# FFN up and down products by one level of Strassen's scheme, in two phases with the inner rows kept in DRAM

## The chip, the cores and the metric

The kernel runs on one core of one Trainium2 chip. The metric is the device time of one execution in microseconds; of several executions the median is given. A core has five engines that run at the same time, each with a queue of its own that it works off in order: TensorE (PE in the profile; PEld is its weight load), VectorE (DVE), ScalarE (ACT), GpSimd (POOL) and SyncE (SP), which here only issues transfers. They wait for each other by semaphores. SBUF and PSUM are the memories on the chip, DRAM the one beside it.

## The reference, cut to what matters

One layer of a decoder runs over 1040 prompt tokens and 32 sample tokens, 1072 in all. Its first half (projections, sparse attention, a short convolution, gates) is not touched. The second half is a feed-forward network with a causal convolution over three tokens in it:

```python
D_MODEL, D_FF = 1024, 2816
x = x + mixed @ w_o
hn2 = rms_norm(x, norm2)
ua, ub = jnp.split(hn2 @ ffn_up, 2, axis=-1)
ua_c, ffn_new = causal_dwconv(ua, ffn_prev, ffn_conv_w)
x = x + (jax.nn.silu(ua_c) * ub) @ ffn_down
y = rms_norm(x, norm_final)
```

`ffn_up` is 1024 x 5632, `ffn_down` 2816 x 1024, and everything is float32. The kernel holds activations turned, features on the 128 partitions and tokens along the row.

## The kernel before

**A product.** Each operand is split into a high part that TensorE's fast float32 form holds exactly and a low part, the rest: ScalarE makes the high part by a copy into that form, GpSimd (for weights) or VectorE (for x) the low part by a subtraction. `split_product` (L221) then issues three matmuls for each pair of 128x128 weights and token chunk: high by high, high by low, low by high. The tokens, padded to 1074, go in three chunks of 358 columns into three banks of PSUM; with eight banks there are two such accumulators (`core.acc(0)`, `core.acc(1)`).

**The stage around the change.** `mix_and_ffn_stage` (L2263) writes out the queue of every engine by hand. TensorE first makes eight tiles of the gated mix and eight tiles of `mixed @ w_o`; VectorE adds each of those to x (L2783), ScalarE squares it (L2583), VectorE sums the squares, and at the seventh tile the FFN begins. The norm's root is not applied to the operand: x times its gain goes into the products, and the root `rb` of each token multiplies the result when it is taken from PSUM.

**The FFN before.** The 2816 inner features are 22 blocks of 128. A block j has two up products of 72 matmuls each (`project`, eight blocks of x by three chunks by three): gate rows a into accumulator 0, rows b into accumulator 1. VectorE takes a (L2812), runs the convolution (L2826 to L2840), ScalarE applies silu (L2613), VectorE takes b (L2818), GpSimd multiplies (L2710), ScalarE and GpSimd split the result. Two blocks on, `collect` multiplies a pair of blocks with the down weights: for each of the eight output tiles 18 matmuls, which VectorE adds to x (L2848). TensorE's order is two up products, eight down tiles, two up products, and so on, in a loop over ten pairs of blocks and an eleventh pair behind it. The inner rows never leave SBUF. SyncE fetches one 512 KB tile of weights for each product.

**The end.** As the last down tiles are added, ScalarE squares each (L2660) and multiplies the gain in (L2662), VectorE sums the squares (L2777); then come the root, 9 x 8 transposes on TensorE (L2528), a scaling from PSUM by ScalarE and VectorE, and the stores.

Of the kernel before, what the change touches and what calls it, by code (L numbers as in the profile page):

```python
# [31 lines left out]
D = 1024  # L32
# [2229 lines left out]

def mix_and_ffn_stage(nc, core, wm, block, attention):  # L2263
# [12 lines left out]
    EARLY = 5  # L2276
    g2 = At(nc, Map.R2, Map.END)
    g1 = At(nc, Map.R1, Map.W)
    gh, gl = [], []
    for k in range(KB):  # L2280
        at = g2 if k < EARLY else g1
        gh.append(at(f"x_gain_hi{k}", [128, TW], F32R))
        gl.append(at(f"x_gain_lo{k}", [128, TW], F32R))
    sq = g2("x_squared", [128, TW])
    total = g2("squares_total", [128, TW])
    rb = sq

    p = g1("ffn_a", [128, TW + 2])
    ub, u, s, h = (g1(n, [128, TW]) for n in ("ffn_b", "ffn_conv", "ffn_silu", "ffn_inner"))
    hh = [g1(f"ffn_inner_hi{x}", [128, TW], F32R) for x in range(2)]  # L2290
    hl = [g1(f"ffn_inner_lo{x}", [128, TW], F32R) for x in range(2)]
    taps = g1("ffn_taps", [128, 19])
    p6 = g1("ffn_samples", [128, NB, 6])
    states = g1("ffn_states", [128, FB, 18])
    out = nc.alloc_sbuf_tensor_at("ffn_states_out", [18, FF], F32, offset=Map.R1)
    mean, seed = u, s

    last2 = At(nc, Map.R2, Map.R2 + EARLY * 2 * 4320)
    lhh = [last2(f"ffn_last_hi{x}", [128, TW], F32R) for x in range(2)]
    lhl = [last2(f"ffn_last_lo{x}", [128, TW], F32R) for x in range(2)]  # L2300
    rows = [last2(f"y_rows{x}", [128, D]) for x in range(5)]

    freed = At(nc, (Map.C + 4 * CONSTS["cos"][0] + 31) // 32 * 32, Map.C + 4 * CONST_W)
    odd_hi = freed("w_odd_hi", [128, 1024], F32R)
    odd_at = freed.at
    odd_raw = freed("w_odd_raw", [128, 1024])
    odd_lo = nc.alloc_sbuf_tensor_at("w_odd_lo", [128, 1024], F32R, offset=odd_at)
    down_raw, down_hi, down_lo = (core.wr[2], odd_raw), (core.wh[2], odd_hi), (core.wl[2], odd_lo)
    last_raw, last_hi, last_lo = (core.wr[2], core.wr[1]), (core.wh[0], core.wh[1]), (core.wl[0], core.wl[1])

    loads = PA + KB
    pairs = FB // 2
    L = pairs - 1
# [4 lines left out]
    g_hi, g_lo = sem("gain_hi"), sem("gain_lo")  # L2318
    ss_ok, mean_ok, logged, seeded, newton, rb_ok = (
        sem("ss_ok"), sem("mean_ok"), sem("logged"), sem("seeded"), sem("newton"), sem("rb_ok"))  # L2320
    a_in, b_in, d_in = sem("a_in"), sem("b_in"), [sem("d_in_even"), sem("d_in_odd")]
    a_hi, b_hi, d_hi, a_lo, b_lo, d_lo = (sem(n) for n in ("a_hi", "b_hi", "d_hi", "a_lo", "b_lo", "d_lo"))
    up_a, up_b, down, added = sem("up_a"), sem("up_b"), sem("down"), sem("added")
    ua_ok, ub_ok, taps_ok, p6_ok = sem("ua_ok"), sem("ub_ok"), sem("taps_ok"), sem("p6_ok")
    conv, conv_ok, silued, padded = sem("conv"), sem("conv_ok"), sem("silued"), sem("padded")
    h_ok, h_hi, h_lo = sem("h_ok"), sem("h_hi"), sem("h_lo")
# [10 lines left out]

    def ysrc(t):
        return core.flat((6, 0, 2)[t % 3], D, ROWS[t])
# [3 lines left out]
    def _(sp):  # L2343
        def fetch_a(j):
            sp.dma_start(core.wr[0][:].rearrange("p (k m) -> p k m", m=128), by_rows(wup, bass.ds(128 * j, 128)))\
                .then_inc(a_in, 16)

        def fetch_b(j):
            sp.dma_start(core.wr[1][:].rearrange("p (k m) -> p k m", m=128), by_rows(wup, bass.ds(128 * j + FF, 128)))\
                .then_inc(b_in, 16)  # L2350

        def fetch_d(j, odd):
            sp.dma_start(down_raw[odd][:], wdown[bass.ds(128 * j, 128), :]).then_inc(d_in[odd], 16)

        sp.wait_ge(attention.s_valued, attention.sample_values)
        fetch_d(1, 1)
# [9 lines left out]
        assert loads % 3 == 0  # L2366
        sp.wait_ge(wm.lo_done, loads - 2)
# [3 lines left out]
        sp.wait_ge(wm.lo_done, loads)  # L2371
        fetch_d(0, 0)

        def later(p, first=False, last=False):
            sp.wait_ge(a_lo, 2 * p + 1)
            fetch_a(2 * p + 1)
            sp.wait_ge(b_lo, 2 * p + 1)
            fetch_b(2 * p + 1)
            if not last:
                sp.wait_ge(a_lo, 2 * p + 2)  # L2380
                fetch_a(2 * p + 2)
                sp.wait_ge(b_lo, 2 * p + 2)
                fetch_b(2 * p + 2)
            if last:
                sp.wait_ge(b_lo, FB)
                sp.dma_start(last_raw[1][:], wdown[FF - 128:FF, :]).then_inc(d_in[1], 16)
            elif not first:
                sp.wait_ge(down, 8 * p)
                fetch_d(2 * p + 1, 1)
            if not last:  # L2390
                sp.wait_ge(d_lo, 2 * p + 1)
                fetch_d(2 * p + 2, 0)

        later(0, first=True)
# [22 lines left out]
    def _(pe):  # L2417
# [37 lines left out]
        def collect(p, dh, dl, th, tl, free, between=None):  # L2455
# [3 lines left out]
            for d in range(KB):  # L2459
# [8 lines left out]
                if between:  # L2468
                    between(d)
# [484 lines left out]
```

## Time and profile before

| | |
|---|---|
| median of 3 runs | 1930.23 us (1928.53 to 1931.34) |
| span of the profiled execution | 1939.5 us, 28417 instructions |
| TensorE busy | 1798.1 us, 93% |
| VectorE, ScalarE, GpSimd busy | 1067.6, 511.2, 593.9 us |
| granted TensorE clock, mean | 0.960 |

The span is one execution seen by the profiler, from the first to the last instruction; it is 9 us above the median of the runs. Busy times of matmuls overlap, since the next begins before the one before has drained; the distance of two starts says what a matmul takes in a stream. A granted clock of 1.00 is 2.4 GHz, 0.50 is 1.2 GHz.

### The profile page before, as it was taken

To read this page: it belongs to the slowest core of one execution; us is meant where nothing else is said; L and a number is where in the kernel's file an instruction comes from. 1 tells how busy PE (TensorE), PEld (TensorE's weight loads), DVE (VectorE), ACT (ScalarE), POOL (GpSimd) and SP (SyncE) were. 2 spreads that over 40 slices of the span, in tenths; PEclk is the share of its full clock that TensorE was granted. 3 is DMA by queue.
4 is the path that set the end of the run, shared out by engine and by line. 5 is a ranking of instruction groups with operands and counts; after the bars stand their busy time and mean duration, and the time that the engine had idled before them with its cause. 6 is when DMAs were issued, how large, how long until landed. Compare 5 with 4: busy or idle time off the path is not lost.

```text
span 1939.5 us, 28417 instructions
## 1 busy us (share of the span) xinstructions
PE 1798.1 (93%) x11467; PEld 1688.1 (87%) x11467; DVE 1067.6 (55%) x1862; ACT 511.2 (26%) x744; POOL 593.9 (31%) x321
## 2 busy tenths in 40 slices
PE   4958999899999969888789999999999999999997
PEld 4833999899999857665579999999999999999996
DVE  4363757788889878766444345344344333343335
ACT  3242011112111345654532231111111111211115
POOL 1543133222222412122244224333423423433420
PEclk7979999999999979999889999999999999999998
DMA  7232221222221023243555102111111111111102
GB/s 252 60 95 68 55 55 34 61 78 72 89 80 43 26 87 111 86 153 131 165 189 192 44 23 65 44 43 43 43 48 39 54 43 32 54 43 43 33 16 90
DMA packets 130808, 144.59 MB, mean 75 GB/s; under 512 B 15981, under 2 KB 110925, under 8 KB 130309
## 3 DMA queue, kind: packets, MB, share of 16 engines
q1 hardware_dynamic: 113832, 77.56, 13.9%
q0 software_dynamic: 11920, 46.35, 7.2%
q10 hardware_dynamic: 4978, 19.59, 2.7%
q8 instruction: 55, 0.90, 0.2%
q14 instruction: 23, 0.19, 0.0%
HBM read 123.74 MB, written 19.13 MB: 74 GB/s over the span
## 4 chain that ended last, share of the span: by engine, by line
PE 58%; ACT 2%; DVE 1%; issue 1%; DMA 1%; another core or an unknown queue 0%; POOL 0%; DVEq 0%; ACTq 0%; SPq 0%
PE ps L229 48%; PE ps L1888 3%; PE ps L1870 2%; PE ps L1932 2%; PE ps L1854 1%; PE ps L1943 1%; PE ps L1941 1%; PE ps L1969 1%; DVE probs_turned L2154 0%; ACT probs L2076 0%; DMA gathered_kv<-in_cache_v,gather_rows 0%; ACT sample_probs L2038 0%; DVE probs L2225 0%; ACT sample_probs_turned L2048 0%
## 5 line engine op out<-in xcount | busy, mean ns | idle before, releaser
L229 PE MATMUL ps<-act_hi,w_hi 128*128 128x358 f32 (+1 forms) x1080 | 360.8, 334 | 12.2 <-POOL act_lo L464 5.6
L229 PE MATMUL ps<-act_lo,w_hi 128*128 128x358 f32 (+1 forms) x1080 | 354.5, 328 | 0.0
L229 PE MATMUL ps<-act_hi,w_lo 128*128 128x358 f32 (+1 forms) x1080 | 353.6, 327 | 0.0
L229 PE MATMUL ps<-x_gain_lo,w_hi 128*128 128x358 f32 x1056 | 344.8, 327 | 0.0
L229 PE MATMUL ps<-x_gain_hi,w_hi 128*128 128x358 f32 x1056 | 344.6, 326 | 0.0
L229 PE MATMUL ps<-x_gain_hi,w_lo 128*128 128x358 f32 x1056 | 344.4, 326 | 0.0
L551 POOL TENSOR_TENSOR w_lo<-w_raw,w_hi 128x1024 fp32r<-128x1024 f32 (+1 forms) x57 | 138.2, 2425 | 313.8 <-ACT w_hi L546 302.1
L229 PEld LDWEIGHTS ps<-act_hi,w_hi 128*128 128x128 f32 (+1 forms) x1080 | 204.3, 189 | 14.6 <-issue 11.8
L229 PEld LDWEIGHTS ps<-act_lo,w_hi 128*128 128x128 f32 (+1 forms) x1080 | 205.0, 190 | 1.2
L229 PEld LDWEIGHTS ps<-act_hi,w_lo 128*128 128x128 f32 (+1 forms) x1080 | 203.5, 188 | 0.8
L229 PEld LDWEIGHTS ps<-x_gain_lo,w_hi 128*128 128x128 f32 x1056 | 199.3, 189 | 0.2
L229 PEld LDWEIGHTS ps<-x_gain_hi,w_hi 128*128 128x128 f32 x1056 | 198.9, 188 | 0.2
L229 PEld LDWEIGHTS ps<-x_gain_hi,w_lo 128*128 128x128 f32 x1056 | 198.9, 188 | 0.0
L2848 DVE TENSOR_TENSOR xt<-xt,ps 128x1074 f32<-128x1074 f32 x88 | 112.1, 1274 | 143.0 <-PE ps L229 143.0
L1102 DVE TENSOR_SCALAR_CACHE_REDUCE count_junk<-scores,candidate 128x384 uint8<-128x384 f32 (+1 forms) x186 | 163.6, 943 | 0.0
L2812 DVE TENSOR_TENSOR ffn_a<-x_squared,ps 128x1074 f32<-128x1074 f32 x22 | 28.0, 1273 | 217.8 <-PE ps L229 217.8
L2714 POOL TENSOR_TENSOR ffn_inner_lo<-ffn_inner,ffn_inner_hi 128x1074 fp32r<-128x1074 f32 x20 | 50.4, 2522 | 178.4 <-ACT ffn_inner_hi L2617 178.4
L2617 ACT ACTIVATE ffn_inner_hi<-ffn_inner 128x1074 fp32r<-128x1074 f32 x20 | 22.1, 1103 | 253.7 <-PE ps L229 202.1
L2710 POOL TENSOR_TENSOR ffn_inner<-ffn_silu,ffn_b 128x1074 f32<-128x1074 f32 x22 | 55.0, 2502 | 106.1 <-DVE ffn_b L2818 105.9
L546 ACT ACTIVATE w_hi<-w_raw 128x1024 fp32r<-128x1024 f32 (+1 forms) x57 | 59.6, 1046 | 102.5 <-PE ps L229 102.4
L2693 POOL TENSOR_TENSOR w_lo<-w_raw,w_hi 128x1024 fp32r<-128x1024 f32 x22 | 52.9, 2407 | 102.2 <-ACT w_hi L2565 102.2
L2697 POOL TENSOR_TENSOR w_lo<-w_raw,w_hi 128x1024 fp32r<-128x1024 f32 x22 | 53.0, 2407 | 100.5 <-ACT w_hi L2570 100.5
(397 smaller groups left out, 3480.6 us busy)
## 6 DMA issues: line engine op xcount, KB each, us to landing
w_raw<-in_ffn_up SPq DMA_DIRECT2D x44, 512.0 KB, 3.8
w_raw<-in_w_in SPq DMA_DIRECT2D x32, 512.0 KB, 3.8
w_raw<-in_ffn_down SPq DMA_DIRECT2D x12, 512.0 KB, 3.4
w_odd_raw<-in_ffn_down SPq DMA_DIRECT2D x10, 512.0 KB, 3.4
x_save<-xt SPq DMA_DIRECT2D x1, 4296.0 KB, 12.7
mix_b<-row ACTq DMA_DIRECT2D x8, 537.0 KB, 3.5
sig_a<-row ACTq DMA_DIRECT2D x8, 537.0 KB, 2.9
sig_a_in<-sig_a ACTq DMA_DIRECT2D x8, 537.0 KB, 3.8
```

The costliest lines, as they stand in the source:

```text
L229: last = pe.matmul(core.acc(out_set)[0:rows, c, :], w(k), b(k)[:, c * CH:(c + 1) * CH], start=(i == 0 and n == 0), stop=(i == kblocks - 1 ...
L546: act.activation(self.core.wh[slot][:, 0:width], self.core.wr[slot][:, 0:width], ACT.Copy)\
L551: eng.tensor_tensor(self.core.wl[slot][:, 0:width], self.core.wr[slot][:, 0:width], self.core.wh[slot][:, 0:width].bitcast(F32), ALU.subtr ...
L1102: ins = self.dve.tensor_scalar(hd.junk[x % 2][:, 0:part.shape[1]], part, value(i), None, ALU.is_ge, ALU.add, accum_out=hd.count[:, i:i + 1])
L1870: last = pe.matmul(core.flat(first_bank(s, v), NK[qb], n)[:, a:a + width], mine, ks[0][p, a:a + width], start=(x == 0), stop=(x == 2))
L1888: last = pe.matmul(core.flat(5, NKV * n).rearrange("p (v n) -> p v n", v=NKV), a[0:rows, k, :], b[0:rows, k, :, :], start=(k == 0 and x == 0),
L1932: last = pe.transpose(core.flat(6 + b4 % 2, 512)[:, 128 * s:128 * s + 128], got[slot][:, half(r, s)], ident)
L2693: pool.tensor_tensor(core.wl[0][:], core.wr[0][:], core.wh[0][:].bitcast(F32), ALU.subtract).then_inc(a_lo, 1)
L2697: pool.tensor_tensor(core.wl[1][:], core.wr[1][:], core.wh[1][:].bitcast(F32), ALU.subtract).then_inc(b_lo, 1)
L2710: pool.tensor_tensor(h[:], s[:], ub[:], ALU.mult).then_inc(h_ok, 1)
L2714: pool.tensor_tensor(dst[:], h[:], src[:].bitcast(F32), ALU.subtract).then_inc(h_lo, 1)
L2848: dve.tensor_tensor(x, x, core.acc(d % 2), ALU.add).then_inc(added, 1)
```

## The change

One level of Strassen's scheme (in Winograd's form) is put on the FFN's two products. The weights are seen as 2x2 blocks, the activations as two halves of the features by two halves of the 1072 tokens (`N1`, `N2`, 536 each). Seven products of half size, `P1` to `P7`, take the place of eight; some of their operands are sums of blocks, of weights as well as of activations, and the results are sums of products. Products that are added are accumulated in the same place of PSUM, four places of two banks; each half goes in two chunks of 268 columns.

Since up and down both need all four blocks at once, the FFN is now two phases. In the up phase step j makes gate rows a and rows b of inner block j at once (the two row halves of the weights are a and b). Its 168 matmuls are seven products of 24. Weight sums are made by VectorE (`weight_sums`), each of the seven weight operands is split by ScalarE (`hi_w`) and GpSimd (`lo_w`), and the results are put together by ScalarE copies of P1 and P5 and additions on VectorE (`cross`, `join`, `c11`, `c12`, `c21`) and GpSimd (`c22`, and `scale_b`, which applies the root). Convolution, silu and the product `inner` work in one buffer `u`, which SyncE stores to DRAM. x is scaled in place and used as scratch, so it is saved to DRAM first and read back behind the phase. In the down phase a step q takes two pairs of output tiles and two (in the last of six rounds one) pairs of inner blocks, f and f + 11, read back from DRAM; it has seven products of 12 (last round 6) matmuls, each taken from PSUM by an addition into x or into a sum `du`. The operands of the next round are prepared meanwhile (`raw_h`, `hi_h`, `lo_h`), one pair of blocks in two q; the 24 q are written out without a loop.

The diff, cut to the order of the queues:

```diff
+UP = ("P1", "P5", "P2", "P3", "P7", "P6", "P4")
+DOWN = ("P1", "P5", "P7", "P6", "P2", "P3", "P4")
+PLACE_OF = {"P1": 0, "P2": 0, "P5": 1, "P3": 1, "P7": 2, "P4": 2, "P6": 3}
+def fast_product(pe, core, name, kblocks, wh, wl, bh, bl, before=None):
...
+        for c in range(2):
+            cols = slice(c * QTR, (c + 1) * QTR)
+            for n, (w, b) in enumerate(((wh, bh), (wh, bl), (wl, bh))):
+                last = pe.matmul(out[:, c, :], w(k), b(k)[:, cols],
...
     @block.tensor
-            project(0, up_a)
...
-            project(1, up_b)
-            collect(p_ - 1, down_hi, down_lo, hh, hl, lambda d: pe.wait_ge((ua_ok, ub_ok)[d], 2 * p_ + 1))
...
+        up(0, 2, lambda k: pe.wait_ge(o_lo["P2"], k + 1))
+        sum_squares()
...
+        pe.wait_ge(mean_ok, 3)
+        pe.wait_ge(o_lo["P7"], 4)
+        up(0, 4)
...
+        with pe.Fori(1, FB) as j:
+            pe.wait_ge(c11_ok, j)
+            up(j, 0)
+            pe.wait_ge(c12_ok, j)
+            up(j, 1)
+            pe.wait_ge(e1_ok, j + 1)
+            up(j, 2)
+            pe.wait_ge(e5_ok, j + 1)
+            up(j, 3)
+            pe.wait_ge(c21_ok, j)
+            up(j, 4)
+            pe.wait_ge(u2_ok, j)
+            up(j, 5)
+            pe.wait_ge(x_ok, j + 1)
+            up(j, 6)
...
     @block.scalar
+        def up_step(j, following=True):
+            next_hi(j, 6)
+            copy_1(j)
+            if following:
+                next_hi(j + 1, 0)
+            copy_5(j)
+            silu(j - 1)
+            if following:
+                for i in range(1, 6):
+                    next_hi(j + 1, i)
...
+        copy_1(FB - 1)
+        for name in ("P1", "P5"):
+            for g in range(2):
+                hi_h(g, name)
+        copy_5(FB - 1)
+        silu(FB - 2)
...
     @block.gpsimd
+        def up_step(j):
+            lo_w(j, 6)
+            c22(j - 1)
+            scale_b(j - 1)
+            lo_w(j + 1, 0)
+            inner(j - 1)
+            for i in range(1, 6):
+                lo_w(j + 1, i)
...
     @block.vector
+        turns(2, 1)
+        lo_x(3, 1)
+        lo_x(3, 2)
+        lo_x(2, 3)
+        turns(1, 2)
+        lo_x(3, 3)
+        add_up(KB - 1)
+        turns(3, 3)
+        turns(0, 4)
+        lo_turn(4, 3, 3)
+        lo_turn(4, 0, 4)
...
+        def up_step(j):
+            c21(j - 1)
+            convolve(j - 1)
+            fetch_taps(j)
+            weight_sums(j + 1)
+            c11(j)
+            cross(j)
+            join(j)
+            c12(j)
...
+        for name in ("P5", "P7", "P6"):
+            for g in range(2):
+                raw_h(g, name)
+        c11(FB - 1)
+        d_weight_sums(0)
+        for g in range(2):
+            raw_h(g, "P4")
+        for g in range(2):
+            lo_h(g, "P7")
+        cross(FB - 1)
...
+        c21(FB - 1)
+        convolve(FB - 1)
...
+            for n in range(7):
+                evict(q, n)
+                if n == 3 and q + 1 < QS:
+                    d_weight_sums(q + 1)
+                for name in coming.get(n, ()):
+                    (lo_h if second else raw_h)(g, name)
+            tail = q - (QS - DPAIRS)
+            if tail >= 1:
+                add_y(2 * tail - 2)
+                add_y(2 * tail - 1)
```

`turns(k)` makes three operand sums of one block of x, one out of the other; `lo_x` and `lo_turn` are low parts of operands. `evict(q, n)` is the addition that takes product n of step q from PSUM, in the last round with a second addition (of `du`) for three of the seven.

## Rows read from the trace of the kernel before

**Rows 1.** The page's head.

```profile
span 1939.5 us, 28417 instructions
```

**Rows 2.** The chain that ended last, in order: start us, us, what.

```profile
1136.99 1.21 PE ps L2436 x4
...
1140.27 727.33 PE ps L229 x4437
```

**Rows 3.** Timeline of PE around 717 us: start us, us, engine line op.

```profile
717.26 0.29 PE L1888 MATMUL ps<-probs_turned_hi,v_lo 128*128 128x256 f32 x1
...
718.33 0.28 PE L1888 MATMUL ps<-probs_turned_hi,v_lo 128*128 128x256 f32 x1
```

**Rows 4.** Groups of VectorE, shapes apart: busy us, mean ns of one.

```profile
L2159 DVE TENSOR_TENSOR probs_turned_lo<-probs_turned,probs_turned_hi 128x512 fp32r<-128x512 f32 x48 | 32.8, 683 | 0.5 <-ACT probs_turned_hi L2008 0.5
...
L2159 DVE TENSOR_TENSOR probs_turned_lo<-probs_turned,probs_turned_hi 128x256 fp32r<-128x256 f32 x8 | 3.4, 420 | 1.5 <-ACT probs_turned_hi L2008 1.5
...
L2777 DVE TENSOR_TENSOR squares_total<-squares_total,x_squared 128x1074 f32<-128x1074 f32 x7 | 8.9, 1273 | 1.2 <-ACT x_squared L2660 1.2
```

**Rows 5.** Groups of GpSimd, shapes apart.

```profile
L551 POOL TENSOR_TENSOR w_lo<-w_raw,w_hi 128x544 fp32r<-128x544 f32 x1 | 1.3, 1330 | 2.0 <-ACT w_hi L546 2.0
...
L2710 POOL TENSOR_TENSOR ffn_inner<-ffn_silu,ffn_b 128x1074 f32<-128x1074 f32 x22 | 55.0, 2502 | 106.1 <-DVE ffn_b L2818 105.9 <-POOL ffn_last_lo L2714 0.2
L2693 POOL TENSOR_TENSOR w_lo<-w_raw,w_hi 128x1024 fp32r<-128x1024 f32 x21 | 50.5, 2403 | 90.5 <-ACT w_hi L2565 90.5
```

**Rows 6.** Groups of ScalarE, shapes apart.

```profile
L2613 ACT ACTIVATE ffn_silu<-ffn_conv 128x1074 f32<-128x1074 f32 x22 | 24.3, 1102 | 155.1 <-DVE ffn_conv L2840 155.1
```

**Rows 7.** Timelines of VectorE and GpSimd around 1030 us.

```profile
1028.98 3.04 DVE L2763 TENSOR_TENSOR act_lo<-mixed,act_hi 128x1074 fp32r<-128x1074 f32 x1
...
1028.48 2.40 POOL L551 TENSOR_TENSOR w_lo<-w_raw,w_hi 128x1024 fp32r<-128x1024 f32 x1 [3.02 <-ACT w_hi L546]
1030.84 3.58 POOL L2678 TENSOR_TENSOR mixed<-gated,mix_b_in 128x1074 f32<-128x1074 f32 x1
```

**Rows 8.** The same around 1167 us.

```profile
1167.25 2.43 DVE L2827 COPY ffn_samples<-ffn_a 128x32 f32<-128x32 f32 x1
...
1167.22 2.42 POOL L2701 TENSOR_TENSOR w_odd_lo<-w_odd_raw,w_odd_hi 128x1024 fp32r<-128x1024 f32 x1
```

**Rows 9.** The same around 1557 us.

```profile
1557.83 1.28 DVE L2848 TENSOR_TENSOR xt<-xt,ps 128x1074 f32<-128x1074 f32 x1 [1.67 <-PE ps L229]
...
1556.29 2.50 POOL L2710 TENSOR_TENSOR ffn_inner<-ffn_silu,ffn_b 128x1074 f32<-128x1074 f32 x1 [9.63 <-DVE ffn_b L2818]
```

**Rows 10.** Timeline of VectorE, one convolution from its second copy on.

```profile
1522.98 0.17 DVE L2827 COPY ffn_samples<-ffn_a 128x32 f32<-128x32 f32 x1
...
1523.21 0.75 DVE L2834 TENSOR_SCALAR ffn_conv<-ffn_a,ffn_taps 128x1040 f32<-128x1040 f32 x1
1523.88 0.23 DVE L2835 TENSOR_SCALAR ffn_conv<-ffn_samples,ffn_taps 128x32 f32<-128x32 f32 x1
...
1526.87 0.24 DVE L2840 SCALAR_TENSOR_TENSOR ffn_conv<-ffn_samples,ffn_taps,ffn_conv 128x32 f32<-128x32 f32 x1
```

**Rows 11.** Timeline of VectorE, the last tile of `mixed @ w_o`.

```profile
1128.18 1.27 DVE L2783 TENSOR_TENSOR xt<-xt,ps 128x1074 f32<-128x1074 f32 x1 [8.13 <-PE ps L229]
```

**Rows 12.** Timeline of VectorE, the last sum of squares.

```profile
1915.02 1.28 DVE L2777 TENSOR_TENSOR squares_total<-squares_total,x_squared 128x1074 f32<-128x1074 f32 x1 [1.23 <-ACT x_squared L2660]
```

**Rows 13.** PE's timeline behind an idle stretch; windows (busy us of each engine, granted clock).

```profile
984.51 0.67 PE L229 MATMUL ps<-attention_hi,w_hi 128*128 128x358 f32 x1 [2.83 <-DVE attention_lo L2254]
...
987.36 0.33 PE L229 MATMUL ps<-attention_hi,w_hi 128*128 128x358 f32 x1
985.00:987.00 2.00, 2.00 (x8) 2.00 (x8) 0.00 (x0) 0.00 (x0) 2.00 (x2) 0.50 1.01 395
885.00:890.00 5.00, 3.79 (x29) 2.30 (x28) 2.59 (x5) 1.45 (x5) 0.00 (x0) 1.00 0.00 0
```

**Rows 14.** DMA issues by line: KB each, median us to landing.

```profile
w_raw<-in_ffn_up SPq DMA_DIRECT2D x44, 512.0 KB, 3.8
```

More of the change, by code:

```diff
@@ new lines, in lo_h @@
+        def lo_h(g, name):
+            t = tile_of(g, DOWN.index(name))
+            pool.wait_ge(o_hi[name], KB // 2 + g + 1)
+            src = opr[t][:] if name == "P5" else \
+                {"P1": staged(g)[0][:, N1], "P2": staged(g)[1][:, N1], "P3": staged(g)[1][:, N2]}[name]
+            pool.tensor_tensor(opl[t][:], src, oph[t][:].bitcast(F32), ALU.subtract).then_inc(o_lo[name], 1)
+        lo_w(FB - 1, 6)
+        c22(FB - 2)
+        scale_b(FB - 2)
+        for name in ("P1", "P5"):
+            for g in range(2):
+                lo_h(g, name)
@@ new lines, in _ @@
+        inner(FB - 2)
+        lo_d(0, 0)
+        lo_d(0, 1)
+        for name in ("P2", "P3"):
+            for g in range(2):
+                lo_h(g, name)
+        for n in range(2, 7):
+            lo_d(0, n)
+        c22(FB - 1)
+        scale_b(FB - 1)
+        for q in range(QS):
+            g, second = next_pairs(q)
+            for n in range(7):
+                if q + 1 < QS:
+                    lo_d(q + 1, n)
+                if q == 0 and n == 1:
+                    inner(FB - 1)
+                if g is not None and n in (4, 5):
+                    lo_h(g, (("P1", "P5"), ("P2", "P3"))[second][n - 4])
@@ L2794, in _, with cross, c11 @@
                 .then_inc(mean_ok, 1)
+        for x, k in enumerate(TURN_ORDER):
+            lo_turn(6, k, x + 1)
+        def cross(j):
+            dve.wait_ge(prod, 7 * j + 5)
+            dve.wait_ge(e5_ok, j + 1)
+            if not isinstance(j, int) or j:
+                dve.wait_ge(c22_ok, j)
+            else:
+                dve.wait_ge(kept_b, 16)
+            dve.tensor_tensor(two(x75[:]), two(e5[:]), place_of(core, "P7"), ALU.add).then_inc(x_ok, 1)
+        def c11(j):
+            dve.wait_ge(prod, 7 * j + 3)
+            dve.tensor_tensor(two(p[:, 2:2 + HALF]), two(rb[:, N1]), place_of(core, "P2"), ALU.mult).then_inc(c11_ok, 1)
@@ L2795, in _, with c21 @@
+        def c21(j):
+            dve.wait_ge(prod, 7 * j + 7)
+            if not isinstance(j, int) or j:
+                dve.wait_ge(h_ok, j)
+            dve.tensor_tensor(two(ub[:, N1]), two(u2[:]), place_of(core, "P4"), ALU.add).then_inc(c21_ok, 1)
+        cross(0)
         dve.wait_ge(seeded, 1)
@@ new lines, in lo_h @@
+        def lo_h(g, name):
+            t = tile_of(g, DOWN.index(name))
+            dve.wait_ge(o_hi[name], KB // 2 + g + 1)
+            dve.wait_ge(o_raw["P4"], KB // 2 + g + 1)
+            dve.tensor_tensor(opl[t][:], opr[t][:], oph[t][:].bitcast(F32), ALU.subtract).then_inc(o_lo[name], 1)
+        fetch_taps(0)
+        c11(0)
+        join(0)
+        c12(0)
+        weight_sums(1)
+        def up_step(j):
[7 more added lines that the diff above has]
+            c12(j)
@@ new lines, in _ @@
+        up_step(1)
+        with dve.Fori(2, FB - 1) as j:
+            up_step(j)
+        c21(FB - 2)
+        convolve(FB - 2)
+        fetch_taps(FB - 1)
+        for name in ("P5", "P7", "P6"):
+            for g in range(2):
+                raw_h(g, name)
+        c11(FB - 1)
+        d_weight_sums(0)
+        for g in range(2):
+            raw_h(g, "P4")
+        for g in range(2):
+            lo_h(g, "P7")
+        cross(FB - 1)
+        for g in range(2):
+            lo_h(g, "P6")
```

919 lines of the change are left out of this document (577 added, 342 removed).

## The prediction, made before the changed kernel had run

> **What bounds the kernel now.** I read the span first [rows 1], then the chain that ended last, in order of time [rows 2], then the groups of each engine with their shapes apart, and last the timelines of VectorE and GpSimd side by side, since the change gives work to both. The chain shows what bounds: from 1140.27 us on it is one stretch of 4437 matmuls of the FFN on TensorE, 727.33 us without a break: 163.9 ns from one matmul of 358 columns to the next. The FFN has 44 x 72 = 3168 up and 11 x 144 = 1584 down matmuls, 4752 in all, and 4752 x 0.1639 = 778.9 us. It lies between the end of the last output-projection product, where VectorE adds it at 1128.2 [rows 11], and the last sum of squares, which ends at 1916.3 [rows 12]: 788.1 us. The 23.2 us behind that (root, turned rows, stores) are not touched. So TensorE is the bound here, and the other engines wait for it: the up part of one block of 128 inner rows costs 144 x 0.1639 = 23.6 us, the down part of two blocks as much.
>
> **Fewer columns.** The change makes 22 x 168 = 3696 up and 11 x 168 = 1848 down matmuls of 268 columns. No row has that width. The nearest has 256 columns with the same 128x128 weights: nine steps from 717.26 to 718.33, 118.9 ns each [rows 3]. On the line from there to 163.9 ns at 358, 268 columns take 124.2 ns (bounds: 118.9, and 0.749 x 163.9 = 122.7 or, with the whole gap of 12 columns at 1.2 GHz, 128.9). Sum: 5544 x 0.1242 = 688.6 us. TensorE alone would gain 90.3 us, an up step would take 20.9 us (seven products of 2.98) and a down step q 10.4 us. The Trainium skill (TensorE: Matmul & The Clock Gate, Back-to-back issue gap) puts the step at N/2.4 + 2.5 ns. That would be 151.7 ns at 358, where the trace has 163.9, and 114.2 at 268; by it the sum would be some 55 us less. The rows decide.
>
> **The new work, and the port it shares.** An eighth of the products is bought with additions. GpSimd and VectorE share something: at 1028.48 GpSimd begins a subtraction of 2.40 us; VectorE's subtraction of two SBUF tiles, begun at 1028.98, takes 3.04 instead of 1.27; GpSimd's next, from 1030.84, takes 3.58 instead of 2.50 [rows 7]. They ran one after the other: 2.4 + 1.2 + 2.4. Even a copy of 32 elements waits for a whole GpSimd instruction, 2.43 instead of 0.17 us, and GpSimd's next gets in before VectorE's next [rows 8]. With one input from PSUM there is no wait: 1.28 us in the midst of a GpSimd instruction [rows 9]. The Trainium skill (SBUF — State Buffer, Who interferes with whom) says it as an exclusive lock, held for the whole instruction, against VectorE instructions with two SBUF inputs or in a 2-port mode; the rows agree. So in the new loop GpSimd's work and VectorE's SBUF work add up.
>
> Durations: GpSimd 1.33 at 544 and 2.40 at 1024 [rows 5], hence 1.26 for the 512 columns of a weight, 1.31 for 536, 0.69 for 256; back to back they lose 0.04 [rows 7]. VectorE 0.68 at 512, 0.42 at 256, 1.27 at 1074 [rows 4], hence 0.71 at 536 and 0.29 at 128; without a wait between them the next begins 0.08 sooner [rows 10].
>
> **An up step (20 of them in the steady loop).** GpSimd's queue is lo_w 6, c22, scale_b, lo_w 0, inner, lo_w 1 to 5. VectorE's is c21, convolve, taps, four weight sums, c11, cross, join, c12. GpSimd is still at lo_w 5 of the step before when convolve begins; its four small copies are let in one by one behind lo_w 5, lo_w 6, c22 and scale_b, and its first long instruction behind lo_w 0. Then GpSimd stands, since inner needs silu, which needs convolve. The loop closes on itself: GpSimd's ten instructions, 7 x 1.22 + 1.27 + 2 x 2.46 = 14.7; VectorE instructions that go between (two sums, c12's product) 3 x 0.62 = 1.8; the copies 0.3; the rest of convolve 3.9 [rows 10]; from its end to inner 1.6 (silu 1.10 [rows 6] and the rest of the second sum). Sum 22.3 us against 20.9 of TensorE. The wait shows at P4: its operand sum cross stands behind inner and lo_w 1 in the port. Below TensorE's 20.9 it cannot go; if the other two sums lose a turn as well, it is 23.2. I take 22.3: 446 us for 20 steps. The two weight tiles of a step take 3.8 us each from issue to landing [rows 14] and are issued as soon as lo_w 5 and lo_w 6 have let their buffers go, 8 us before the sums need them; the store of a block of inner rows has most of a step. At nothing, hidden behind the products; a tile that came late would add its 3.8.
>
> **The start (step 0).** VectorE does operand and weight sums before it adds the last output tile, so x is whole at 1134.5, not 1129.5: the last lo_x and the four weight sums come at that time, in turns with GpSimd's first lo_w. Behind that stand, before the norm's mean lets P7 begin: 12 turns, 4 lo_x and 2 lo_turn at 0.68, add_up 1.27, 3 means at 0.6, 15.3 us of its own; GpSimd has three lo_w and six lo_op to put between, 3 x 1.22 + 6 x 1.27 = 11.3 us. P7 begins at 1134.5 + 15.3 + 11.3 = 1161.1, where TensorE could be at it by 1142 (four products, and 1.8 for the sums of squares, of which two took 1.21 [rows 2]). Three products (9), c11 (0.9) and the first weight sum of step 1 (1.6) bring it to 1172.6; two long idles each cost clock. After 2.83 us of idleness the granted clock was 0.50, the 1.2 GHz level [rows 13], and the nine matmuls from 984.51 to 987.36 took 2.85 us instead of 1.47: 1.4 us. So 47.2 us to the loop's first full step (bounds: 28 without any turn lost, 50).
>
> **The change of phase (last up step and q 0).** TensorE needs 31.3. copy_5 stands in ScalarE's queue behind the operands P5, these behind convolve (12.6): P3 begins at 15.4, not 9. cross stands behind eight raw sums, four weight sums, c11 and two lo_h, 10 x 0.63 + 0.65 + 4 x 0.4 = 8.6 us of its own, and GpSimd's six lo_h, inner and three lo_d, 7.6 + 2.5 + 1.9 = 12 us: P4 begins at 34, ends at 37. Ahead of the first eviction VectorE still has four lo_h, join, c12 and c21 (to 41 with the turns) and convolve with scale_b in the port (2.5 + 4.2): the first eviction ends and P2 of q 0 begins at 48.5, q 0 ends at 53. With three times 1.4 for the clock 57.2 us (bounds 41 and 62).
>
> **Down (q 1 to 19).** In a pair of q the port has 14 lo_d x 0.65 and 4 lo_h x 1.27 of GpSimd, 8 weight sums x 0.4 and 7 operands x 0.63 of VectorE: 21.8 against TensorE's 20.9. The eviction of P2 is then behind the weight sums, and P1 of the next q waits about 1 us for it in every second q: 10.93 on average (bounds 10.4 and 11.6). 17 x 10.93 = 185.8, and 20.9 for the two without new operands.
>
> **The last four q and the tail.** Products halve to 0.75 us, VectorE's work doesn't: 0.9 + 28 evictions x 0.65 + 12 additions x 0.65 + 12 sums x 0.27 + 8 totals of squares x 1.27 = 40.3 us. Before, the totals hid under 2.95 us of TensorE per tile. TensorE alone would need 20.9 + 5.2. Bounds 39 and 45.
>
> **Sum.** 47.2 + 446 + 57.2 + 185.8 + 20.9 + 40.3 = 797.4 us, against 788.1: 9.3 us more. The profiled execution has a span of 1939.5, the median of the runs is 1930.23; I put the difference on the median: 1939.5 us. The 90 us that TensorE alone would save go into waits: start 24, loop 28, change of phase 26, down 8, last round 14.
>
> **Rivals.**
> Faster, by the loops: the queues slip past one another, and TensorE sets the step. Up then takes 20.9 and q 10.43, 28 + 8 us less: 1903. For it: VectorE's PSUM instructions need no turn [rows 9], and inner might come one sum later, which alone would bring cross forward by a GpSimd instruction. Against it: the port is full by the sum above. It decides below 21.9 us a step, where the sum equals that of before.
> Faster, by the seams: start and change of phase come near their lower bounds, 19 + 16 us less: 1904. For it: VectorE's own work there is half of what I charge.
> Slower still, by the clock: the idle 1.4 us in each up step makes the clock fall, 20 x 1.4 = 28 us: 1967. Against it: from 885 to 890 us TensorE was busy for 3.79 of 5 us and the granted clock stayed 1.00, 2.4 GHz [rows 13].
> The narrower matmul is no shorter (the weight load sets the step): 5544 x 0.1639 = 908.7, over 2050. The 256-column row speaks against it.
>
> **How the numbers follow.** A measurement of this kernel can tell 0.2%, 3.9 us, from no change. My forecast 1939.5, its own range 1922 to 1957: 0.50, of which 0.04 is faster and 0.13 the same. Loops 0.24, seams 0.14, clock 0.10, weight load 0.02. Faster 0.42, same 0.13, slower 0.45. All bounds low give 1866, all high 1981; the range from 1890 to 1966 leaves out both faster rivals together, which would be 1868, and the worst ends.
>
> **What would show it.** In the profile after: 268-column matmuls 124 ns apart; up steps of 22.3 us with one wait of TensorE, at P4, for VectorE's sum; VectorE's small copies of the convolution 1.2 to 2.5 us long; GpSimd and VectorE together near the whole step; two waits of over 5 us between 1128 and 1175, two or three around the change of phase; a last round of some 40 us with VectorE always busy. Wrong would be: a step at 21 us (no lock-step of the queues), evictions that don't overlap GpSimd (more loss), or a granted clock under 1 inside the loop.

## The result, and the profile after

The changed kernel takes 1976.39 us (median of 4 runs, 1970.65 to 1983.08), the kernel before beside it 1929.38: a ratio of 1.0255 (95% interval 1.0225 to 1.0285). Slower was the side that the prediction gave most chance to, but it said 1939.5, with a range up to 1966, and the result lies 10 us above that range.

The page's head:

```profile
span 1978.7 us, 32619 instructions
```

The windows of the FFN, cut where its parts begin (from:to, us; busy time and instructions of TensorE, its weight load, VectorE, ScalarE and GpSimd; granted clock, DMA share, GB/s):

```profile
1118.27:1160.06 41.79, 29.07 (x176) 26.87 (x175) 38.97 (x40) 20.75 (x30) 21.88 (x13) 0.84 0.12 39
1160.06:1609.01 448.95, 421.56 (x3363) 416.76 (x3362) 433.98 (x427) 182.79 (x245) 383.95 (x205) 1.00 0.23 74
1609.01:1661.61 52.60, 37.22 (x254) 36.38 (x252) 52.06 (x59) 16.00 (x31) 34.88 (x24) 0.84 0.42 145
1661.61:1894.36 232.75, 196.81 (x1429) 190.58 (x1429) 158.39 (x246) 74.57 (x181) 150.96 (x156) 0.92 0.27 84
1894.36:1916.28 21.92, 20.98 (x171) 20.76 (x169) 13.86 (x24) 6.00 (x18) 13.61 (x19) 1.00 0.09 25
1916.28:1957.26 40.98, 30.99 (x207) 28.36 (x206) 39.40 (x61) 26.81 (x42) 14.19 (x22) 0.89 0.08 19
```

All 5544 matmuls of the FFN are in the trace, so the first one of each step can be counted off; the cuts are made there. The windows are step 0, the 20 up steps 1 to 20, the last up step with q 0, q 1 to 17, q 18 and 19, and the last four q with the tail up to the last total of squares. Beside the terms of the prediction:

| part | predicted | after | difference |
|---|---|---|---|
| start | 47.2 | 41.8 | -5.4 |
| 20 up steps | 446 | 448.9 | +2.9 |
| last up step and q 0 | 57.2 | 52.6 | -4.6 |
| q 1 to 17 | 185.8 | 232.8 | +47.0 |
| q 18, 19 | 20.9 | 21.9 | +1.0 |
| last four q, tail | 40.3 | 41.0 | +0.7 |
| sum | 797.4 | 839.0 | +41.6 |

Before, the same stretch took 788.1 us [rows 11, 12]; it is 51 us longer. (The spans differ by 39.2 only: in this execution the FFN began 10 us earlier than in that of before, at 1118.2 for 1128.2.) The matmul is nearly what it was to be: the 1254 undisturbed distances in q 1 to 17 average 123.2 ns, for 124.2 predicted. The formula N/2.4 + 2.5 of the Trainium skill (TensorE: Matmul & The Clock Gate, Back-to-back issue gap), which that section gives as the gap of an isolated matmul, leads to an estimate of 114.2 ns; the trace does not bear it out for this stream. Five terms are within 6 us; one is off by more than the whole miss.

The 448.9 us of the 20 up steps are not even: step 1 takes 30.7 us, the other 19 take 22.01 each. The start's late work reaches into step 1, so the start with step 1 is 72.5 us for 69.5 predicted.

The waits of TensorE from 1118 to 1958 (us in total, times, longest):

```profile
PE ps L2293 <- DVE xt L3299: 38.3, 31, 2.7
PE ps L2293 <- DVE p_p L3137: 26.8, 21, 5.7
PE ps L2293 <- ACT p_copy L2783: 8.8, 2, 5.4
PE ps L2602 <- DVE squares_total L3055: 4.8, 1, 4.8
PE ps L2293 <- DVE ffn_conv L3125: 4.5, 1, 4.5
PE ps L2293 <- DVE sums_u L3297: 3.9, 1, 3.9
```

The second row is the up loop: P4 waits for VectorE's sum `cross`, once a step, 1.05 us. The first row is new: evictions of the down phase that come late. This is what holds VectorE there, from its own waits (1661 to 1895 us), and one case from the timelines:

```profile
DVE operand L3225 <- DMA inner<-inner_save: 44.7, 8, 5.8
```

```profile
1789.37 1.35 POOL L3008 TENSOR_TENSOR operand_lo<-inner,operand_hi 128x536 fp32r<-128x536 f32 x1
...
1790.92 0.81 SPq L2468 DMA_DIRECT2D inner<-inner_save  x2
...
1789.99 0.71 DVE L3299 TENSOR_TENSOR xt<-xt,ps 128x536 f32<-128x536 f32 x1 [0.60 <-PE ps L2293]
1796.18 0.72 DVE L3225 TENSOR_TENSOR operand<-inner 128x536 f32<-128x536 f32 x1 [5.47 <-DMA inner<-inner_save]
...
1797.44 0.71 DVE L3299 TENSOR_TENSOR xt<-xt,ps 128x536 f32<-128x536 f32 x1
...
1798.20 0.59 PE L2293 MATMUL ps<-operand_hi,down_P_hi 128*128 128x268 f32 x1 [2.35 <-DVE xt L3299]
1798.59 0.43 PE L2293 MATMUL ps<-operand_lo,down_P_hi 128*128 128x268 f32 x1
1798.82 0.43 PE L2293 MATMUL ps<-operand_hi,down_P_lo 128*128 128x268 f32 x1
1798.20:1801.00 2.80, 2.80 (x12) 2.73 (x12) 2.77 (x6) 0.80 (x3) 0.68 (x1) 0.50 0.00 0
```

All pairs of inner rows from the second on are read back into the same buffer, called the stage here. Its last reader, GpSimd's low part of P3, ends at 1790.7; only then is the next pair issued, at 1790.92. VectorE has done the second eviction of the q at 1790.7, comes to the operand sum of the new pair and stands until 1796.18. The third eviction, that of P7, is behind it in VectorE's queue, and TensorE's P4, which adds into the place that this eviction frees, waits until 1798.20. Then the clock falls: the granted clock from there to 1801.00 is 0.50 (the last line, a window as above), and a matmul takes 0.43 us instead of 0.29.

### The profile page after: what moved, and what is told of

Its sections match the earlier page's. It is cut to its first block, busy times and chain, and to the rows that moved or that the text cites. A ratio compares the mean times of both kernels' runs of the same rounds, so it can differ in the third digit from the quotient of the medians.

```text
span 1978.7 us, 32619 instructions
## 1 busy us (share of the span) xinstructions
PE 1749.1 (88%) x12259; PEld 1624.4 (82%) x12259; DVE 1475.6 (75%) x2324; ACT 694.8 (35%) x1162; POOL 957.6 (48%) x656
## 3 DMA queue, kind: packets, MB, share of 16 engines
q8 instruction: 62, 1.02, 0.2%
## 4 chain that ended last, share of the span: by engine, by line
DVE 25%; PE 24%; issue 9%; ACT 3%; DMA 3%; POOL 2%; DVEq 1%; SPq 0%; ACTq 0%
PE ps L2293 7%; PE ps L229 7%; DVE ffn_conv L3197 4%; DVE w_sum L3068 3%; DVE ffn_conv L3195 3%; PE ps L1888 3%; DVE w_sum L3071 2%; DMA inner<-inner_save 2%; PE ps L1932 2%; PE ps L1870 1%; PE ps L1854 1%; POOL operand_lo L3008 1%; DVE xt L3299 1%; DVE down_sum L3215 1%; PE ps L1943 1%
## 5 line engine op out<-in xcount | busy, mean ns | idle before, releaser
L2293 PE MATMUL ps<-operand_hi,up_P_hi 128*128 128x268 f32 x1232 | 359.7, 292 | 46.4 <-DVE p_p L3137 26.8
L2293 PE MATMUL ps<-operand_lo,up_P_hi 128*128 128x268 f32 x1232 | 356.1, 289 | 0.0
L2293 PE MATMUL ps<-operand_hi,up_P_lo 128*128 128x268 f32 x1232 | 356.0, 289 | 0.0
L2293 PEld LDWEIGHTS ps<-operand_hi,up_P_hi 128*128 128x128 f32 x1232 | 236.7, 192 | 52.4 <-POOL up_P_lo L2936 28.6
L2293 PEld LDWEIGHTS ps<-operand_lo,up_P_hi 128*128 128x128 f32 x1232 | 236.4, 192 | 0.3 <-issue 0.3
L2293 PEld LDWEIGHTS ps<-operand_hi,up_P_lo 128*128 128x128 f32 x1232 | 236.0, 192 | 0.0
L2293 PE MATMUL ps<-operand_hi,down_P_hi 128*128 128x268 f32 x616 | 188.7, 306 | 46.3 <-DVE xt L3299 38.3
L2293 PE MATMUL ps<-operand_lo,down_P_hi 128*128 128x268 f32 x616 | 184.0, 299 | 0.0
L2293 PE MATMUL ps<-operand_hi,down_P_lo 128*128 128x268 f32 x616 | 183.9, 299 | 0.0
L2936 POOL TENSOR_TENSOR up_P_lo<-w_sum,up_P_hi 128x512 fp32r<-128x512 f32 x88 | 132.3, 1523 | 15.9 <-ACT up_P_hi L2725 15.9
```

The source lines that it names most:

```text
L2293: last = pe.matmul(out[:, c, :], w(k), b(k)[:, cols], start=(name in OPENING and k == 0 and n == 0), stop=(k == kblocks - 1 and n == 2), s ...
L2936: pool.tensor_tensor(lo[:], up_src[i], hi[:].bitcast(F32), ALU.subtract).then_inc(w_lo, 1)
```

## The experiments

Theory A says that the late freeing of the stage, with VectorE's queue behind the transfer, makes the 47 us. There are two rivals. B says that GpSimd and VectorE are simply full in a pair of q; C says that the clock (0.92 in that stretch) has a reason of its own. Each time below is the median of the runs with the edit, each ratio is taken to the kernel before, run beside it, with the 95% interval in brackets.

**e1, stage freed a q earlier.** P1, P2, P3 and the operand sums, all that reads the stage, are made in the first q of a pair.

```diff
-coming = () if g is None else ("P2", "P3", "P4") if second else ("P1", "P5", "P7", "P6")
+coming = () if g is None else ("P6", "P4") if second else ("P1", "P2", "P3", "P5", "P7")
...
             fetch_d(q)
+            if q % 2 and (q + 3) // 2 < FP:
+                stage_read(q // 2 + 1)
+                fetch_h(q // 2 + 2)
```

> The operands that read the staged pair of inner rows (P1, P2, P3 and the four sums) are all made in the first q of a pair, the rest (low part of P5, P6 and P4) in the second; the next pair is fetched at the start of that second q, a whole q before it is needed. No work is added or taken. Theory A (the one staged pair is freed too late, VectorE stands in front of the fetch with the evictions behind it): the waits of VectorE for the fetch go, a pair of q falls from 27.3 to about 22 us, q 1 to 17 from 232.8 to 186-195, and the run from 1976 to about 1932. Theory B (GpSimd and VectorE together are full in a pair of q): the same work stays, q 1 to 17 stays above 220 and the run above 1965. Theory C (the granted clock of this stretch is low for a reason of its own): the waits may go, but the matmuls stay longer than 123 ns and about half of the 47 us stays.

The kernel takes 1941.16 us, a ratio of 1.0065 (1.0045 to 1.0086). q 1 to 17 take 195.1 us, and VectorE no longer waits for a transfer there. The window of q 1 to 17:

```profile
1661.18:1856.25 195.07, 179.47 (x1428) 176.60 (x1428) 166.72 (x247) 75.80 (x185) 156.97 (x158) 1.00 0.33 100
```

GpSimd does 6 us more in 38 us less, so B falls; the clock is 1.00, so C falls. The clock was a part of the price, though. In the changed kernel 141 of the 1428 distances between matmuls of this stretch are 0.15 to 0.33 us, together 14.0 us more than at 0.1227, and those above 0.33 us hold 42.9 us of idleness; in e1 the two are 1.4 and 17.9 us. Of the 37.7 us between the two, 25.1 were waiting and 12.6 the lower clock behind the waits.

**e2, operand sums behind later evictions.** The fetch is as late as in the changed kernel.

```diff
-                {1: ("P5", "P7"), 2: ("P6",), 4: ("P4",)}
+                {4: ("P5", "P7"), 5: ("P6",), 6: ("P4",)}
```

> The fetch of a pair stays where it is, but VectorE makes the four operand sums behind evictions 4, 5 and 6 of the q instead of 1, 2 and 4, and ScalarE takes them as late. Theory A, in the form that what costs is the queue (evictions behind an operand sum that waits for a transfer): the transfer has landed by eviction 4, VectorE no longer stands, a pair of q falls to 22-24 us and the run to 1930-1945. If what costs is that the operands themselves come late, this makes them later still and q 1 to 17 stays at 233 or gets longer. Theory B (the port is full): no change beyond 5 us.

The kernel takes 1940.18 us, a ratio of 1.0056 (1.0037 to 1.0075); q 1 to 17 take 195.2 us. VectorE's wait for the fetch falls from 44.7 us to 1.8:

```profile
DVE operand L3225 <- DMA inner<-inner_save: 1.8, 3, 0.8
```

So a late transfer alone costs nothing here: either the transfer earlier or the queue in another order takes 38 of the 47 us away. The other 9 are not in the fetch (e6, below).

**e3, one function table.** In the loop of the changed kernel ScalarE loads a function table twice a step, 1.28 us each, which the prediction had not counted (40 loads; the kernel before has one for its 22 silus). One of the loads stands ahead of the high part for which GpSimd waits.

```profile
1411.17 1.28 ACT L2725 ACT_TABLE_LOAD   x1 [3.52 <-PE ps L2293]
...
1413.18 2.35 POOL L2936 TENSOR_TENSOR up_P_lo<-w_raw,up_P_hi 128x512 fp32r<-128x512 f32 x1 [3.06 <-ACT up_P_hi L2725]
...
1414.29 1.28 DVE L3197 SCALAR_TENSOR_TENSOR ffn_conv<-ffn_samples,ffn_taps,ffn_conv 128x32 f32<-128x32 f32 x1
1415.61 2.32 DVE L3195 SCALAR_TENSOR_TENSOR ffn_conv<-ffn_a,ffn_taps,ffn_conv 128x1040 f32<-128x1040 f32 x1
1417.86 2.48 DVE L3197 SCALAR_TENSOR_TENSOR ffn_conv<-ffn_samples,ffn_taps,ffn_conv 128x32 f32<-128x32 f32 x1
```

```diff
-        with act.Fori(1, FB - 1) as j:
+        up_step(1)
+        with act.Fori(2, FB - 1) as j:
```

> ScalarE's first step of the up loop is written out ahead of the loop, so that its function table is that of silu when the loop is entered and both table loads of every step (1.28 us each) go; all else is the same. If the step closes through GpSimd's queue and the port alone, as the prediction has it, ScalarE's loads stand beside other work and the step stays at 22.0 us (run within 4 us of 1976). If the load in front of the weight's high part (released by the end of P4 of the step before, with GpSimd waiting for it) is a link of that closed loop, the step loses up to 1.28 us, to TensorE's own 20.6 to 20.9, and 20 steps give back 21 to 26 us: about 1952.

The loop is then entered with silu's table, and no load is left in it. The kernel takes 1971.77 us, a ratio of 1.0221 (1.0201 to 1.0240). Nineteen steps fall from 22.01 to 21.46 us, P4's wait from 1.05 to 0.51 (below, 17 steps): 10.4 us in all, less than the load's length, more than nothing. GpSimd no longer waits ahead of that low part, but stands 3.98 us for silu a little later. What came earlier was in part lost in turns at the port that GpSimd and VectorE share: on average of twelve steps, from the end of `c21` to the end of the convolution it is now 9.65 us for 8.52, and from there on 1.7 us less to the end of P4's sum.

```profile
PE ps L2293 <- DVE p_p L3138: 8.7, 17, 0.5
```

The medians differ by 4.6 us only; in this profile q 1 to 17 took 236.6 us, 3.9 more than without the edit.

**e4, order at the change of phase.**

```diff
+        cross(FB - 1)
         d_weight_sums(0)
...
-        cross(FB - 1)
...
         c21(FB - 1)
-        convolve(FB - 1)
...
+                if q == 0 and n == 2:
+                    convolve(FB - 1)
```

> In the last up step the copy of P5 and silu come ahead of ScalarE's down operands P5, GpSimd's product of inner rows likewise, VectorE's sum for P4 comes ahead of the down weights' sums and of the operand sums P4, and the last convolution comes behind the third eviction of q 0 instead of ahead of the first. If the waits there are the order of the queues, as the prediction has it, the last up step and q 0 fall from 52.6 us to about 42 and the run by 8 to 12. If the port is what fills them, the same work ends at the same time and the run stays within 4 us of 1976.

The kernel takes 1981.19 us, a ratio of 1.0279 (1.0258 to 1.0301): nothing is gained, and the 5 us above the changed kernel lie within the two intervals. The last up step falls from 36.2 us to 25.5, q 0 grows from 16.5 to 31.1: together 56.5 for 52.6. VectorE's waits there are for transfers that the convolution had covered:

```profile
DVE operand L3225 <- DMA inner<-inner_save: 3.4, 1, 3.4
DVE xt L3300 <- DMA xt<-x_save: 3.4, 1, 3.4
```

**e5, a low part ahead of the product.** With e3's edit; ScalarE's high part of that weight is moved too, ahead of silu:

```diff
             lo_w(j + 1, 0)
+            lo_w(j + 1, 2)
             inner(j - 1)
-            for i in range(1, 6):
+            for i in (1, 3, 4, 5):
                 lo_w(j + 1, i)
```

> As e3 (no table loads in the loop), and in each up step the weight of P2, which needs no weight sum, is split ahead of the product of inner rows, in the 4 us in which GpSimd stands and waits for silu, instead of behind it. The same instructions, one of 1.3 us earlier. If the step closes through the order of GpSimd's queue (that low part stands between the product and the sums, the sums stand ahead of P4's sum), the wait at P4 goes and the step falls from 21.46 to TensorE's 20.7-20.9: 11 to 15 us under e3. If the port itself is full (GpSimd's instructions and VectorE's SBUF instructions add up to the step), the convolution, which runs in that gap, gets longer by what the sums gain, and the step stays within 0.2 us of 21.46: run within 5 us of e3.

The kernel takes 1989.36 us, a ratio of 1.0334 (1.0309 to 1.0360). Both expectations missed: the step grows to 22.48 us, by 1.02 against e3, and the wait at P4 to 1.53. The convolution's last instruction, 0.25 us in e3 (the first line), now takes 1.28, in turns with the moved low part:

```profile
1413.84 0.25 DVE L3198 SCALAR_TENSOR_TENSOR ffn_conv<-ffn_samples,ffn_taps,ffn_conv 128x32 f32<-128x32 f32 x1
...
1419.44 1.28 DVE L3205 SCALAR_TENSOR_TENSOR ffn_conv<-ffn_samples,ffn_taps,ffn_conv 128x32 f32<-128x32 f32 x1
...
1418.91 1.75 POOL L2943 TENSOR_TENSOR up_P_lo<-w_raw,up_P_hi 128x512 fp32r<-128x512 f32 x1 [2.00 <-ACT up_P_hi L2729]
...
1420.75 1.10 ACT L2791 ACTIVATE ffn_conv<-ffn_conv 128x1072 f32<-128x1072 f32 x1 [1.91 <-DVE ffn_conv L3205]
```

Silu begins as soon as the convolution ends (the last line), so the moved high part does not hold it up. The 1.03 us go on whole into silu, the product, the sums and P4. GpSimd's pause was not spare: it is when the convolution has the port to itself.

**e6, weight sums behind the eviction of P2.** With e1's edit. There P1 still waits 1.15 us, in every second q and not in three of four as the expectation has it; in the first q of a round P5 waits 0.80 us as well. The edit also puts VectorE's low parts of P6 and P4 one eviction later.

```diff
-                if n == 3 and q + 1 < QS:
+                if n == 4 and q + 1 < QS:
                     d_weight_sums(q + 1)
```

> As e1 (stage freed a q earlier), and VectorE makes the weight sums of the next q behind the eviction of P2 instead of ahead of it. The prediction had P1 of the next q wait about 1 us for that eviction; e1 shows 1.15 us in three q of four. If that order is the cause, the wait goes, q 1 to 17 fall from 195 to 180-186 us and the run from 1941 to 1926-1932. If port turns fill the time anyway, the wait moves to another product and q 1 to 17 stays above 192.

The kernel takes 1954.79 us, a ratio of 1.0135 (1.0110 to 1.0161): q 1 to 17 take 209.0 us, not 195. The waits at P1 are gone, but P5 now waits in every q, four times 2.8 us (and four times 1.4 to 2.1):

```profile
PE ps L2293 <- DVE sums_u L3307: 11.3, 4, 2.9
PE ps L2293 <- DVE xt L3307: 9.7, 14, 2.1
...
1698.87 0.70 DVE L3307 TENSOR_TENSOR sums_u<-sums_u,ps 128x536 f32<-128x536 f32 x1
1698.87 1.31 POOL L3016 TENSOR_TENSOR operand_lo<-operand,operand_hi 128x536 fp32r<-128x536 f32 x1
1700.28 0.36 PE L2293 MATMUL ps<-operand_hi,down_P_hi 128*128 128x268 f32 x1 [2.85 <-DVE sums_u L3307]
```

The first row names an addition of VectorE, but in all four cases that addition had ended 0.7 us before TensorE went on. What ended 0.10 us before is GpSimd's low part of the operand of P5 for the new round, which stands in its queue behind the low parts of the weights. That the weight sums' place makes P1 wait is shown; that the wait could be had for nothing is not: weights that come later hold up the next product, by way of VectorE's additions and of GpSimd's queue.

**e7, e1 with e5 and e6.** No diff of its own.

> e1, e5 and e6 together. The gains lie in different stretches and should add: by the order of the queues 1941 - 12 - 22 = about 1907; by a full port 1941 - 3 - 10 = about 1928. Before is 1928 to 1930.

The kernel takes 1964.91 us, a ratio of 1.0199 (1.0177 to 1.0221), above both expectations. What e5 and e6 lose adds: the step is 22.48 us again, q 1 to 17 take 206.5.

**e8, totals on GpSimd.** With the edits of e1, e3 and e6; GpSimd makes five of the eight totals of squares.

```diff
+                pool.wait_ge(y_total, e)
+                pool.tensor_tensor(ytotal[:], ytotal[:], ysq[e % 3][:], ALU.add).then_inc(y_total, 1)
```

> e1, e3 and e6 together, and five of the eight totals of squares in the last round go from VectorE to GpSimd, which has little to do there. The prediction had the last round bound by VectorE (41 us for 21 of TensorE). VectorE loses 5 x 1.28 = 6.4 us of work; if it is the bound there and the port costs little (its 12 additions of sums_u and 16 weight sums may wait for a GpSimd instruction of 2.4 us), the last round and tail fall from 41 to 35-37 us; if each of the five holds the port in front of a VectorE addition, nothing is gained.

The kernel takes 1949.88 us, a ratio of 1.0111 (1.0087 to 1.0135). The last round with its tail takes 45.9 us, 2.7 more than in e6, which is worse than either expectation: four of the totals stand in one row at the end, behind GpSimd's weights.

```profile
1909.96 10.92 POOL L3047 TENSOR_TENSOR y_squares_total<-y_squares_total,y_squared 128x1072 f32<-128x1072 f32 x4
```

**e9, e1 and e3 together.**

> e1 and e3 together: the stage freed a q earlier (37 us less than the changed kernel in the profiles) and no table loads in the up loop (0.55 us a step, 10.4 in all). They lie in different stretches and should add: 1941 - 10 = about 1930, beside 1928 of before. If the loop's gain is given back at the change of phase, 1937 to 1941.

The kernel takes 1928.88 us beside 1929.09 of before, a ratio of 1.0003 (0.9992 to 1.0014). The gains add, and the scheme stands level with the eight products.

**e10, the first tap on ScalarE.** Added to e9:

```diff
-            dve.tensor_scalar(u[:, 0:TP], p[:, 0:TP], taps[:, 16:17], None, ALU.mult)
...
+            act.activation(u[:, 0:TP], p[:, 0:TP], ACT.Copy, scale=taps[:, 16:17]).then_inc(tap_ok, 1)
```

> As e9, and the first of the convolution's three long instructions (0.75 us alone, 1.85 in turns with GpSimd; 22 times) goes from VectorE to ScalarE, which is busy 31% of the loop. e5 lengthened the step by bringing GpSimd work into the gap of the convolution; so what sets the step is the length of that gap. If the port and VectorE are the bound of the up loop, this takes 0.5 to 0.8 us from each step, down to TensorE's 20.9: 10 to 15 us under e9, about 1917. If the step closes through ScalarE's silu and the queue behind it, nothing changes, or the handshake with ScalarE adds 0.3 us a step.

The kernel takes 1914.02 us, a ratio of 0.9928 (0.9911 to 0.9946): 0.7% less than the kernel before, and the interval leaves out 1. The step is 20.79 us, 168 matmuls at 123.8 ns; the wait at P4 is gone. The window of 17 of these steps, in which TensorE is never idle:

```profile
1200.00:1560.00 360.00, 360.00 (x2911) 359.19 (x2910) 338.83 (x349) 133.50 (x191) 315.04 (x175) 1.00 0.24 76
```

One instruction of 0.75 us taken from VectorE makes the stretch from `c21` to the end of the convolution 0.68 us shorter (8.97 for 9.65) and the step 0.67, where e5, which only changed the order, lost 1.02. The FFN now takes 777.1 us (1110.6 to 1887.7), 11 less than before.

**e11, weight sums split.** e10, with two of four sums behind the eviction of P2.

```diff
+                if n == 4 and q + 1 < QS:
+                    d_weight_sums_2(q + 1)
```

> As e10, and two of the four weight sums of the next q (for P3 and P6) go behind the eviction of P2, the two that are needed first (P5, P7) stay ahead of it. e6 moved all four and the weights came late: two waits of 2 and 3 us in each four q. With two moved, P1's wait of 1.15 us halves in three q of four: q 1 to 17 fall from 195 to 186-190, the run by 5 to 8 us against e10. If even these two sums make weights late, q 1 to 17 stay at 195 or get longer.

The kernel takes 1915.39 us, a ratio of 0.9937 (0.9919 to 0.9956), the same as e10. q 1 to 17 fall only to 194.2 us from 196.6: the waits at P1 are gone, longer ones at P5 have come. The last four q with the tail take 43.1 us for 40.9.

**e12, change of phase with its cover.** e10 with e4's order; the reload and the fetch begin when the stage has been read, and `join` and `c12` stand ahead of the low parts.

```diff
-        pair_read(0)
+        stage_read(0)
         x_reload(0)
         x_reload(4)
+        stage_read(1)
+        fetch_h(2)
```

> As e10, with the reordering of e4 at the change of phase, and what e4 lacked: the reload of the first two tiles and the fetch of the third pair begin once the stage has been read (some 8 us earlier), and the sums that free the buffers of P6 and P3 come ahead of the down operands' low parts. In e4 the last up step lost 10.7 us and q 0 gained 14.6: VectorE stood 3.4 us for a reload and 3.4 us for the fetch, which the last convolution used to cover, and 7 us of low parts stood ahead of the scaled half for P5. If these covers are what e4 lost, the last up step and q 0 fall from 52.0 us (e10) to 42-46 and the run by 6 to 10, to about 1906. If GpSimd's work and VectorE's fill the stretch whatever the order, they stay at 50 to 53 and the run at 1914.

The kernel takes 1914.19 us, a ratio of 0.9931 (0.9916 to 0.9947): no change against e10. The last up step and q 0 take 51.5 us, 24.5 and 27.0:

```profile
1584.70:1636.21 51.51, 35.86 (x254) 35.03 (x252) 48.65 (x57) 18.08 (x33) 37.49 (x25) 0.88 0.41 132
```

VectorE's waits for transfers are 0.7 us, for 6.8 in e4. So the covers take back what e4 lost (51.5 us for 56.5), but nothing beyond that: with the first order it is 52.0 (e10). VectorE is busy, its turns in the port included, for 48.7 of the 51.5 us; in the changed kernel it was for 52.1 of 52.6. TensorE's waits have moved into q 0 and behind it, 6.1 us at P7 of q 0 and 5.7 at P1 of q 1, both for VectorE. That VectorE's work with its turns is the bound there, whatever comes first, fits these numbers, but is not shown: the only run that took work out of the stretch is e10, by two taps, and there it fell from 52.6 us (e9) to 52.0.

## Why the prediction failed, point by point

**The step that failed** is "Down (q 1 to 19)", with the bounds 10.4 and 11.6 us a q: measured 13.69. It counted what GpSimd and VectorE do in a pair of q and left out where the operands come from: the read-back of a pair was put at nothing without a reason, though the kernel shows the single stage and the order of the queues. After the last low part it takes some 5 us until the pair is there (1790.9 to 1796.2), with VectorE's evictions queued behind it. e1 and e2 take it away in two independent ways, to 11.47 and 11.48 us, inside the bounds. The wait that the term did have, about 1 us at P1 in every second q for the eviction of P2, is there in e1, 1.15 us. e1's FFN takes 799.9 us against the prediction's 797.4, and its runs 1941.2 against 1939.5: without this one chain the forecast would have held. That it would have come so near is in part luck: in e1 the start and the change of phase are 10.1 us under their terms, q 1 to 17 are 9.3 over and the 20 up steps 2.9 over. A range built from bounds on the terms that were seen could not hold the chain.

**Idle time costs clock in a loop too.** The prediction charged 1.4 us behind five idles of the seams, and none in the loops. In q 1 to 17 the longer distances of matmuls cost 14.0 us, 12.6 more than in e1. The clock rival was placed in the up loop, where it did not hold: with 1.05 us of waiting a step (second window above), and with 1.53 in e5 (below), the granted clock stays 1.00.

```profile
1200.00:1560.00 360.00, 335.56 (x2692) 332.24 (x2692) 345.76 (x337) 104.76 (x160) 276.98 (x162) 1.00 0.22 71
```

**The up step** was right in size (22.01 for 22.3) and in its wait, at P4. The links were not all right. VectorE's small copies mostly slip through (0.17 us); it is the long instructions of the convolution and its sample parts that take turns (1.28 to 2.48 us, above). And a table load that the sum did not have is in the loop, worth 0.55 us a step (e3). So the size was in part luck: the sum without the load said 22.3, and without the load the step is 21.46. (The upper bound of 23.2 is a slip: two more turns of 0.62 us on 22.3 give 23.5.) That GpSimd's work and VectorE's SBUF work close the loop is borne out by e5 and e10: between e3, e5, e9 and e10 the convolution's length moves the step one for one. The Trainium skill (SBUF — State Buffer, Who interferes with whom) gives the shared pair to whoever comes first for a whole instruction; the rows of e5 agree (0.25 us becomes 1.28).

**Start, change of phase, last round** came 5.4 and 4.6 us shorter and 0.7 longer than predicted. The start's gain is not one: step 1 takes 8.7 us more than those behind it. P7(0) began 31.3 us after the last `w_o` product, predicted 32.9; at the change of phase the waits for P3, P4 and the first eviction are there, 5.4, 5.7 and 3.9 us. The rival "faster by the seams" supposed that the order leaves slack: at the change of phase e4 and e12 find none, and the start was not tried. In the last round VectorE works 39.4 of 41.0 us, as said.

**The rivals.** "Faster by the loops" set the deciding point about right, at 21.9 us a step: with the fetch out of the way the kernel is level with before at 21.47 (e9), and 0.7% faster with the step at TensorE's pace, 20.79 (e10, 1914 us). The changed kernel itself reached neither. Two things stay open. One is the 16 us that TensorE still waits in q 1 to 17 (e10), 13 for VectorE's additions, most of them behind the weight sums, and 3 at P5 in the first q of a round, where GpSimd's low part ends last; e6 and e11 did not get them back. The other is the 30 us by which the first two up steps exceed 20.8 us each (41.8 and 30.0 in e10), on which no experiment was made.

## What to carry to other kernels

When a change keeps an intermediate in DRAM, price its way back like any other term: who reads the buffer last, how long the transfer takes from there, and what is queued behind the first instruction that needs it, above all on the engine that empties PSUM. Where two engines share a port, changing the order moves the wait and may lengthen the chain (e4 to e7, e12); moving an instruction from one of them to a third engine that has time gained here (e10). And a stretch that lost 25 us to waits lost half as much again to the clock (e1).

## What the hardware showed that was not expected

- A loop in which ScalarE alternates copy and silu held two table loads of 1.28 us in each pass; with the first pass written out ahead of it, none. The Trainium skill (ScalarE activation tables: per-element evaluation and per-set limits, Table sets in the compiler and the runtime) says that loads are placed block by block; the 40 loads in a loop of 20 passes agree.
- TensorE's clock: after a wait of 2.35 us the granted clock was 0.50, the 1.2 GHz level, and the next matmuls took 0.43 us instead of 0.29 (1798.20, above); waits of 1.53 us every 22.5 us left the granted clock at 1.00 (e5).
- One matmul of 268 columns takes 123.2 ns in a stream, one of 358 took 163.9 [rows 2]: three quarters of the columns, 0.752 of the time.
